# Reordering ScalarE and VectorE work around the output features of two branches in a two-layer hybrid mixer kernel

## The edit

On ScalarE, `rope_rows` (a copy of 32 rows out of PSUM) moves from ahead of the logarithm of HGRN2's norm to behind `out_high(HG, l)`. `swap_halves`, four copies that mLSTM's scores need, moves from ahead of `out_high` and the evacuation of `rg` to behind both. `retention_decay` of heads 0 and 1 moves to between the squares of mLSTM's output and the square root that ends its norm; before, head 0 stood behind that square root and head 1 behind the evacuation of `ql`. On VectorE, in layer 0 alone, `mixer_dot(14)` moves from ahead of `branch_features(HG, 0)` to behind it, and `mixer_dot(15)` moves from ahead of gate tile 0 to between tiles 0 and 1. TensorE, GpSimd and the DMA queue keep their order. No instruction of arithmetic is added or removed.

```diff
@@ branch_features, ScalarE
                     part_high(l, ("gate", HG, 0))
                 act.preload_act_table_set("natural_log_exp_and_others")
-                if n == HG:
-                    rope_rows(l)
                 for j in range(2):
                     ps = read(act, ("os", n, l, j))
@@ branch_tokens, ScalarE
                     act.activation(SQ[:, g, :], src, ACT.Square).then_inc(*s_oa.up(("osq", ML, l, g)))
+                retention_decay(l, 0)
+                retention_decay(l, 1)
                 act.preload_act_table(ACT.Sqrt)
                 for g in rounds:
                     act.wait_ge(*s_ov.at(("sum", ML, l, g)))
                     act.activation(broot[:, g, :], bsum[:, g, :], ACT.Sqrt, bias=tab("eps"), scale=1.0 / HD)\
                         .then_inc(*s_oa.up(("ort", ML, l, g)))
-                retention_decay(l, 0)
@@ mla_latents, ScalarE
                     act.activation(QL_SQ[j][:, 0:nt], ps[:, 0:nt], ACT.Square).then_inc(*s_aa.up(("qlsq", l, j)))
-                retention_decay(l, 1)
                 act.wait_ge(*s_og.at(("og", ML, l, last_round)))
@@ ScalarE, main list
                 branch_features(HG, l)
+                out_high(HG, l)
+                rope_rows(l)
+                for j in range(2):
+                    evac(l, "rg", j)
                 swap_halves(l)
-                out_high(HG, l)
-                for j in range(2):
-                    evac(l, "rg", j)
                 merge(l, HG, [0, 1])
@@ VectorE, main list
                 mlstm_rows(l)
-                if l == 0:
-                    mixer_dot(14)
                 branch_features(HG, l)
                 if l == 0:
                     retention_decays()
+                    mixer_dot(14)
+                merge(l, HG, [0])
+                if l == 0:
                     mixer_dot(15)
-                merge(l, HG, [0, 1])
+                merge(l, HG, [1])
                 mlstm(l)
```

More of the change, by code:

```diff
@@ L1856, in _ @@
                 branch_features(HG, l)
-                swap_halves(l)
                 out_high(HG, l)
+                rope_rows(l)
                 for j in range(2):
                     evac(l, "rg", j)
+                swap_halves(l)
                 merge(l, HG, [0, 1])
```

## What the kernel has to compute

```python
def merge(outs, gate_pre):
    gates = jax.nn.sigmoid(gate_pre).reshape(gate_pre.shape[:-1] + (N_BRANCH, D_MODEL))
    acc = gates[..., 0, :] * (outs[0] @ w_branch[0])
    for n in range(1, N_BRANCH):
        acc = acc + gates[..., n, :] * (outs[n] @ w_branch[n])
    return acc @ w_out

# hybrid_mixer: what each branch gives
[merge_heads(oa),
 merge_heads(rms_norm(ob, hg_norm_g)) * jax.nn.silu(cols[7]),      # HGRN2
 merge_heads(rms_norm(oc, ml_norm_g)) * jax.nn.sigmoid(cols[11]),  # mLSTM
 merge_heads(rms_norm(od, rt_norm_g)) * jax.nn.silu(cols[16])]     # retention
# retention: per head a constant decay log_gamma, so decays are exp(log_gamma * distance)

# per layer
mod = jax.nn.silu(c) @ w_mod[l] + b_mod[l]        # shifts, scales and gates of the layer
x = x + g1 * o_lat
x = x + g2 * sq_relu_mlp(modulate(x, norm2_g[l], sh2, sc2), w_ff1[l], w_ff2[l])
```

## The kernel as it stood

| what | value |
| --- | --- |
| time, median of 3 runs | 1540.92 us (1536.64 to 1545.84) |
| profiled execution: its time | 1540.92 us |
| profiled execution: its span | 1539.1 us |
| granted TensorE clock, mean | 0.994 |
| TensorE matmul busy | 1512.1 us (98%) |
| VectorE busy | 948.9 us (62%) |
| ScalarE busy | 663.8 us (43%) |
| GpSimd busy | 200.8 us (13%) |
| share of TensorE in the chain that ended last | 92% |
| share of VectorE, ScalarE in that chain | 3%, 3% |

### Profiler output for the unedited kernel

How to read it: one execution, slowest core, us unless ns; L and a number is a source line. 1 busy time by engine, 2 the same in 40 slices (tenths; PEclk the granted TensorE clock), 3 DMA queues, 4 the chain that set the end, 5 groups by cost and what they waited for, 6 DMA issues and landing times.

```text
span 1539.1 us, 24055 instructions
## 1 busy us (share of the span) xinstructions
PE 1512.1 (98%) x9976; PEld 1270.2 (83%) x9976; DVE 948.9 (62%) x1512; ACT 663.8 (43%) x1004; POOL 200.8 (13%) x172
## 2 busy tenths in 40 slices
PE   8999999999999999999999999999999999999999
PEld 4888877885667888888888888889898679999999
DVE  4776457654643486698755554587387575665553
ACT  4622543263444433542123423553356644564452
POOL 0000002233001120120002200000014301121130
PEclk9999998999999999999999999999999999999999
DMA  9521332022122432266555565131332334455553
GB/s 382 191 89 57 109 140 101 28 91 84 54 106 68 170 137 85 112 245 215 191 191 192 191 207 169 59 118 60 141 124 91 129 104 138 165 192 192 180 179 107
DMA packets 37341, 214.87 MB, mean 140 GB/s; under 512 B 4017, under 2 KB 7729, under 8 KB 13553
## 3 DMA queue, kind: packets, MB, share of 16 engines
q1 hardware_dynamic: 37234, 213.35, 39.4%
HBM read 211.24 MB, written 2.10 MB: 139 GB/s over the span
## 4 chain that ended last, share of the span: by engine, by line
PE 92%; DVE 3%; ACT 3%; issue 1%; DMA 1%; POOL 0%; SPq 0%; DVEq 0%; ACTq 0%
PE ps L1177 11%; PE ps L1176 11%; PE ps L1178 11%; PE ps L571 10%; PE ps L572 10%; PE ps L573 10%; PE ps L780 3%; PE ps L1005 2%; PE ps L549 2%; PE ps L582 2%; PE ps L583 1%; PE ps L584 1%; PE ps L1121 1%; PE ps L762 1%; PE ps L763 1%; PE ps L764 1%
## 5 line engine op out<-in xcount | busy, mean ns | idle before, releaser
L573 PE MATMUL ps<-parts 128*128 128x512 f32 (+1 forms) x944 | 322.7, 342 | 0.0
L1178 PE MATMUL ps<-parts 128*128 128x512 f32 (+1 forms) x960 | 322.7, 336 | 0.0
L1177 PE MATMUL ps<-parts 128*128 128x512 f32 (+1 forms) x928 | 311.9, 336 | 0.0
L1176 PE MATMUL ps<-parts 128*128 128x512 f32 (+1 forms) x928 | 311.9, 336 | 0.0
L2022 DVE TENSOR_TENSOR parts<-ring,parts 128x1024 fp32r<-128x1024 f32 x124 | 150.1, 1252 | 138.7 <-ACT parts L1536 138.7
L1536 ACT ACTIVATE parts<-ring 128x1024 fp32r<-128x1024 f32 x124 | 124.4, 1051 | 243.2 <-PE ps L1178 234.8
L1178 PEld LDWEIGHTS ps<-parts 128*128 128x128 f32 x960 | 182.3, 190 | 18.7
L573 PEld LDWEIGHTS ps<-parts 128*128 128x128 f32 x944 | 179.4, 190 | 20.8
L1176 PEld LDWEIGHTS ps<-parts 128*128 128x128 f32 x928 | 176.2, 190 | 18.2
L1177 PEld LDWEIGHTS ps<-parts 128*128 128x128 f32 x928 | 176.2, 190 | 17.9
L571 PE MATMUL ps<-parts 128*128 128x512 f32 (+1 forms) x544 | 190.7, 350 | 0.0
(11 more groups left out here) (315 smaller groups left out, 2585.3 us busy)
## 6 DMA issues: line engine op xcount, KB each, us to landing
ring<-in_w_ff SPq DMA_DIRECT2D x64, 1024.0 KB, 4.9
ring<-in_w_in SPq DMA_DIRECT2D x58, 1024.0 KB, 4.9
ring<-in_w_mod_rows SPq DMA_DIRECT2D x31, 1024.0 KB, 4.7
arena<-in_w_mod_rows SPq DMA_DIRECT2D x9, 1024.0 KB, 7.4
arena<-in_w_mod SPq DMA_DIRECT2D x8, 1024.0 KB, 17.8
ring<-in_w_branch SPq DMA_DIRECT2D x32, 256.0 KB, 5.2
ring<-in_w_out SPq DMA_DIRECT2D x8, 1024.0 KB, 4.9
ring<-in_w_in SPq DMA_DIRECT2D x6, 512.0 KB, 8.6
```

The costliest lines, as they stand in the source:

```text
L573: last = pe.matmul(ps[0:m, 0:n], w_lo[:, k, c], x_hi[:, k, 0:n], start=False, stop=(k == KD - 1))
L1176: pe.matmul(ps[:, 0:nt], w_hi[:, k, c], x_hi[:, k, 0:nt], start=(k == 0), stop=False)
L1177: pe.matmul(ps[:, 0:nt], w_hi[:, k, c], x_lo[:, k, 0:nt], start=False, stop=False)
L1178: last = pe.matmul(ps[:, 0:nt], w_lo[:, k, c], x_hi[:, k, 0:nt], start=False, stop=(k == kt - 1))
```

## Measured

The edit cost 0.68% of the run time.

| | before | changed |
| --- | --- | --- |
| time, median | 1542.84 us (10 runs, 1535.84 to 1546.53) | 1552.31 us (10 runs, 1551.03 to 1556.09) |
| ratio | | 1.0068, 95% interval 1.0051 to 1.0087 |
| span of the profiled execution | 1539.1 us | 1551.4 us |
| granted TensorE clock, mean | 0.994 | 0.990 |
| TensorE matmul busy | 1512.1 us | 1518.9 us |

The change costs 9.5 us (1552.31 - 1542.84). VectorE and ScalarE do the same work in the same time. TensorE, with the same 9976 matmuls, is *busy* 6.8 us longer: some of its matmuls ran slower.

The account below looks back on a forecast made before the run. The prediction took TensorE, busy 98% of the span, to bound the kernel, so only its waits count. The terms -1.0 + 3.2 + 1.8 + 0.5 gave +4.5 us, 1545.4 us, range 1539 to 1551.

Parts of the forecast that it names:

- the sum: All waits of TensorE added over both layers: -1.0 + 3.2 + 1.8 + 0.5 = +4.5 us.
- The swap and the 32-row copy in layer 1: Layer 1, ScalarE: both now stand behind its wait for VectorE, ahead of the next high part; TensorE about 3.2 us later.
- The decays ahead of the square root: Behind mLSTM: the root waits for four exponentials; TensorE waits about 1.8 us more for the low part in layer 1.
- The chain: Behind mLSTM, ahead of the root: two exponentials, GpSimd's mask and add of head 0, another exponential, 6.9 us in all.
- The next high part: ScalarE's high part behind the square root of mLSTM's norm: some 3.8 us later.
- the forecast's own rule: High part's delay behind mLSTM: 6.9 us less the table load and two exponentials that stood between root and high part.
- a gain of 0.5 us: Layer 0: 1.0 us gained ahead of mLSTM's scores, an estimated 0.5 us lost behind mLSTM.
- VectorE's reorder: Layer 0: the 1.73 us wait ahead of mLSTM's scores goes, the third score bank still waits for tile 1; 1.0 us gained.
- The 0.5 us forecast as a loss behind mLSTM in layer 0: Layer 0: `ql` is twice as long and hides all but an estimated 0.5 us of the later high part.

## Review

### Why the prediction was wrong

**The outcome.** The change made the kernel 9.5 us slower (1542.84 to 1552.31 us, ratio 1.0068, interval 1.0051 to 1.0087). The forecast was 1545.4 us, within 1539 to 1551. The main cause is ScalarE's new order in layer 1 (two small copies behind a wait of ScalarE's own, and the decay tiles of two heads ahead of the square root of mLSTM's norm): it makes TensorE wait 5.3 us longer there (3.3 and 2.0), and TensorE then runs at half clock behind each wait. In the profiled executions, 8.1 of the 12.3 us by which the span grew are these waits and the half clock around them. Averaged over the runs, with each run's lost clock taken from its granted share, 5.8 us are waits and 4.9 us are lost clock. Of the 4.9 us, the profile shows 3.4 at these two waits. The other 1.5 us lie elsewhere, and their cause stays open.

**The step that failed: the sum had no term for TensorE's clock.** It counted a microsecond of waiting as one microsecond, and its waits alone (4.5 us forecast, 5.8 measured over the runs) would have stayed within the range. In the kernel before, 1120 to 1200 us are granted 1.00, the full clock of 2.4 GHz. In the changed kernel TensorE idled 4.00 us and 3.12 us there, and at the end of each idle the clock was granted at 0.50 (1.2 GHz) for a while: 0.83 over 10 us each time, which is 1.7 us each. That this is effect and not chance was shown by filling the two waits with 14 matmuls whose results nobody reads: the waits ended with the same instructions, both stretches were granted 1.00, and the eight scores took 1.14 us instead of 2.08. All four kernels that had one of these two waits, unfilled, show a lowered clock behind it in their profile, four times 1.7 us and twice 3.4; the four that had none, or a filled one, are granted 1.00 from 1120 to 1200 us or in the stretches of the waits. The Trainium skill, "TensorE: Matmul & The Clock Gate", Part 1, says that the clock's default state is throttled and that activity releases it; the filled waits agree.

**Lost clock is not all lost time.** With the waits filled, 1.5 us of the 8.1 us of layer 1 came back, not 3.4. At full clock TensorE reached a later product too early and waited 1.09 us for VectorE, which half clock had hidden. So at full clock ScalarE's new order costs about 6.6 us in layer 1, where the forecast had 5.0. The filled kernel took 1549.4 us against 1552.3, but only these 1.5 us are shown to come from the filled waits.

**Part of the clock term cannot be forecast from one trace.** In layer 0 lost clock moves about. The kernel before lost 6.8 us at 250 to 275 us, where TensorE's records run without idle but many are mLSTM's value products of only 65 columns; the changed kernel lost as much at 290 to 310 us instead, and 1.7 us each at 237 to 250 and 340 to 352 us. Runs of one kernel differ in this: the kernel before was granted 0.992 to 0.999 of the clock, and took 1546 us at the one end and 1535 us at the other. Much of the spread of its times is this, and the range of the forecast did not allow for it. The lost clock of the parts does not add up either: against the kernel before in runs beside them, the two copies alone lost 0.9 us more, the decays alone 1.0 more and VectorE's part alone 2.5 less, but ScalarE's moves together lost 5.4 more and the whole change 4.9 more. Why is open.

**The swap and the 32-row copy in layer 1: right.** The forecast was that they no longer hide in ScalarE's own wait and push the next high part back by 3.2 us. TensorE's wait ahead of mLSTM's scores went from 0.69 to 4.00 us, +3.3. With these two moves alone the kernel took 1547.57 us against 1542.47.

**The decays ahead of the square root: size right, place and parts wrong.** 1.8 us more waiting for the low part of the next weight block was forecast; it was about 2.0 us, but as a new 3.12 us wait for mLSTM's normalized output less 1.0 us at the low part. The size is partly luck: with the waits filled, TensorE waits 1.09 us more a little later, as said above. The chain was as said: GpSimd's add of head 0 stands between the third and fourth exponential, and VectorE idles 7.72 us for the root. The next high part was forecast 3.8 us later. By the forecast's own rule (6.9 us, less the table load of 1.28 us and the two exponentials of 2.19 us) it is 3.4, and 3.6 was measured. What was left out is VectorE's multiply by the root: 2.33 us, against 0.69 before, because GpSimd's add of head 1 ran at the same time. In the kernel before, the multiply and the low part behind it:

```profile
1174.73 0.69 DVE L2264 TENSOR_TENSOR RS<-arena,broot 128x512 f32<-128x512 f32 x1
...
1179.91 4.08 DVE L1981 TENSOR_TENSOR parts<-ring,whi 128x1024 fp32r<-128x1024 f32 x2 [4.49 <-ACT whi L1474]
```

GpSimd's add and VectorE's instructions in the changed kernel:

```profile
1190.17 2.35 POOL L2733 TENSOR_TENSOR arena<-arena 128x1024 f32<-128x1024 f32 x1
```

```profile
1190.50 0.20 DVE L2260 RECIPROCAL broot<-broot 128x8 f32<-128x8 f32 x1 [7.72 <-ACT broot L1638]
1190.73 2.33 DVE L2263 TENSOR_TENSOR RS<-arena,broot 128x512 f32<-128x512 f32 x1
1192.99 2.35 DVE L1980 TENSOR_TENSOR parts<-ring,whi 128x1024 fp32r<-128x1024 f32 x2
```

The multiply ends at 1193.06 us, 0.54 us behind GpSimd's add, and the low part behind it, free of GpSimd, takes 2.35 us. Before, that low part took 4.08 us beside GpSimd and the multiply took 0.69 alone, so the overlap has moved from one VectorE instruction to another. The Trainium skill, "GPSIMD Engine Reference", section 1, says that the SBUF interfaces are shared with VectorE and that VectorE instructions with two SBUF inputs contend for them; both instructions here are of that kind, and the trace agrees. With the decays moved alone the kernel took 1546.82 us against 1542.47.

**Layer 0: a gain of 0.5 us was forecast, and none came.** That was 1.0 us gained by VectorE's reorder less 0.5 us lost behind mLSTM. Taken alone, VectorE's reorder does what was said in the trace: the 1.73 us wait becomes 0.84 us at the third score bank (forecast: 1.0 us gained, measured 0.9). That kernel took 1540.65 against 1542.47 us, but this difference is lost clock, which varies from run to run. What failed is that the parts were added as if each stood alone. ScalarE's copies delay the high part of gate tile 1 in layer 0 too, from 227.83 to 229.88 us. In the kernel before VectorE did not notice, because it idled 4.88 us for the transfer of block 15's rows and then computed the block:

```profile
230.24 1.23 DVE L2067 SCALAR_TENSOR_TENSOR arena<-arena 128x1024 f32<-128x1024 f32 x1 [4.88 <-DMA arena<-in_w_mod_rows]
```

In its new order it stands waiting for the high part for 1.25 us, and the third bank's wait is 1.62 us. The matmuls behind it start 0.30 us later than in the kernel before, and 0.26 us of this was there at 102 us already. With VectorE's reorder taken back out of the changed kernel, 1.92 us of waiting stands in place of 1.62. The 0.5 us forecast as a loss behind mLSTM in layer 0 shows as no wait in the trace.

### What to carry to other kernels

- On an engine busy 98% of the time, price a new wait of 3 to 4 us at its own length and half clock behind it: here 7.1 us of idle (4.00 and 3.12) lost 3.4 us of clock, of which 1.5 us were time that filling the waits brought back. If the wait can't be removed, matmuls in a bank that is about to be overwritten keep the clock, but count their records: an fp32 one of 256 columns took twice 0.216 us. Then look for the next wait behind, which half clock may have hidden.
- Work that hides in an engine's own wait is free. Look at what it would delay if it stood behind that wait: the swap's 2.56 us and the copy's 0.59 us were hidden before, and TensorE waited 3.3 us longer after.
- Two reorders that each act on the same hand-over (here the high part from ScalarE and the low part on VectorE) do not add up; follow the chain with both in place.

### What the runs showed of the hardware

- TensorE's granted clock fell to 0.50 around the end of idles of 3.12 and 4.00 us, and stayed at 1.00 where matmuls left only 0.35 and 0.51 us of these two idles. It also fell in a stretch where the records show no idle but many short products (0.73 over 25 us in the kernel before).
- Within one kernel the lost clock varied from run to run: granted 0.992 to 0.999 in the kernel before, with times of 1546 and 1535 us at the ends.
- A VectorE tensor-tensor of 128x512 took 2.33 us beside a GpSimd add and 0.69 us without one.
